# Prompt rows merged before the sample rows, and the row tiles around LayerNorm in another order

## What was changed

1. The prompt heads' places in phases 2 and 3 are closer together, so that the last is done at unit 9 of phase 3. Behind unit 11 come the RMSNorm steps of tiles 0 and 1, behind unit 12 their merge transposes, and then the last `select` of the sample rows.
2. The first half of tile 0's w_o products is begun before the sample rows are normed; the sample rows' transposes follow, then the second half, the sample products, and tile 1's products last.
3. LayerNorms go in the order of tiles 0, 2, 1. Before the dense FFN, `gate_and_up` runs two steps on the 128 columns of tile 0 and does their other 160 columns later. After the dense FFN, the transposes of each tile stand between the first projection units, and the projection order starts with k and v of tile 0.
4. The slots of layer 1's projection weights and of its cache units are permuted to follow that order.
5. The expert sum starts from alpha times `x_tok` and not from zero, and the last LayerNorm works on it in place.

```diff
@@ -143,10 +143,10 @@
-PROJ_SLOTS = ((2, 3, 4, 5, 6, 0), (0, 6, 1, 2, 3, 4))
+PROJ_SLOTS = ((2, 3, 4, 5, 6, 0), (1, 0, 6, 3, 2, 4))
 WO_SLOTS = ((6, 1), (3, 5))
 CYCLE = ((2, 3, 4, 5, 0, 6, 1), (0, 6, 1, 2, 4, 3, 5))
-UNIT_SLOTS = ((1, 2, 3, 4, 5), (5, 0, 6, 1, 2))
+UNIT_SLOTS = ((1, 2, 3, 4, 5), (5, 1, 0, 6, 2))
 WORK_SLOTS = ((5, 6, 0), (2, 3, 4))
 DENSE_CHUNKS = [(c, min(FPC, FF // P - FPC * c)) for c in range(-(-FF // CH))]
 DENSE_F = FF // P
...
@@ -156,8 +156,10 @@
 MOE_F = FFE // P
 
 KV_CHUNKS = (1, 2, 4, 5)
-PROJ_STEPS = [(c, n) for c in range(5) for n in range(T - 1 if c in KV_CHUNKS else FPC)]
+PROJ_ORDER = (1, 2, 0, 4, 3, 5)
+PROJ_STEPS = [(1, 0), (2, 0), (1, 1), (2, 1)] + [(c, n) for c in (0, 4, 3) for n in range(T - 1 if c in KV_CHUNKS else FPC)]
 PROJ_STEPS += [("sample", None)] + [(5, n) for n in range(T - 1)]
+TILE_ORDER = (0, 2, 1)
 PROJ_UNITS = len(PROJ_STEPS)
 SAMPLE_UNIT = PROJ_STEPS.index(("sample", None))
 PROJ_COPIES = PROJ_UNITS + len(KV_CHUNKS) - 1
...
@@ -182,9 +184,10 @@
 UNITS = 4 * NU
 POSITIONS = 9
 HEAD_PLACES = {"score": [(0, 1), (0, 3), (0, 6), (0, 9), (0, 12), (1, 8), (1, 11), (2, 7)] +
-               [(2, 10), (2, 12), (3, 1), (3, 3), (3, 5), (3, 7), (3, 9), (3, 11)],
+               [(2, 9), (2, 11), (3, 0), (3, 1), (3, 3), (3, 4), (3, 6), (3, 7)],
                "probs": [(0, 4), (0, 7), (0, 10), (1, 0), (1, 3), (1, 11), (2, 1), (2, 10)] +
-               [(2, 12), (3, 1), (3, 3), (3, 5), (3, 7), (3, 9), (3, 11), (3, 12)]}
+               [(2, 12), (3, 0), (3, 2), (3, 3), (3, 5), (3, 6), (3, 8), (3, 9)]}
+RMS_PLACE = (3, 11)
 
 
 def attention_order():
...
@@ -206,13 +209,18 @@
                     turned = heads[0]
             if phase in (1, 2) and n == 0:
                 steps.append(("weigh", phase - 1))
+            if (phase, n) == RMS_PLACE:
+                steps += [("rms", t) for t in range(T - 1)]
         if phase < 2:
             steps += [("new_keys", g), ("take_scores", g)]
         else:
             if phase == 2:
                 steps += [("turn", 1, 0), ("turn", 1, 1)]
+            if phase == 3:
+                steps += [("merge", t) for t in range(T - 1)]
             steps.append(("select", g))
-    return steps + [("sum", turned)]
+    assert turned is None
+    return steps
 
 
 ORDER = attention_order()
...
@@ -225,7 +233,7 @@
 HEAD_ORDER = [(1, h) for h in range(HEADS)] + [(0, h) for h in range(HEADS)]
-UNITS_OF = {"key": 4, "probs": 1}
+UNITS_OF = {"key": 4, "probs": 1, "merge": 2}
 UNIT_AT, ATT_UNITS = {}, 0
 for _step in ORDER:
     UNIT_AT[_step] = ATT_UNITS
...
@@ -555,7 +563,7 @@
         for L in range(LAYERS):
             w_in = ins["w_in"][L].rearrange("(k p) f -> p k f", p=P)
-            for c in range(6):
+            for c in PROJ_ORDER:
                 chunk((L, "proj", c), PROJ_SLOTS[L][c], w_in[:, :, c * CH:(c + 1) * CH], KD,
                       (proj_done, PROJ_UNITS * L + last_use(c)))
             w_o = ins["w_o"][L].rearrange("(k p) f -> p k f", p=P)
...
@@ -803,7 +811,7 @@
                         spill_load(n, e, i)
             for t, dst in enumerate((y_p[0, 0:P, :], y_p[0, P:SEQ, :], y_s.rearrange("b t d -> (b t) d"))):
                 sp.wait_ge(ln_done, 2 * T * LAYERS - T + t + 1)
-                sp.dma_start(dst, x_tok[0:ROWS[t], t, :]).then_inc(stored_y, 16)
+                sp.dma_start(dst, o_or_acc[0:ROWS[t], t, :]).then_inc(stored_y, 16)
             sp.wait_ge(stored_y, 16 * T)
 
         @block.gpsimd
...
@@ -859,25 +867,36 @@
                     last = pe.transpose(o, src, ident[0:src.shape[0], 0:src.shape[0]])
                 last.then_inc(tp_full, 1)
 
-            def token_to_feature(u, src):
-
-                for t, ready in enumerate(src):
-                    ready(t)
-                    r = ROWS[t]
-                    for g in range(2):
-                        transpose_unit(u + 2 * t + g, [src_tok[0:r, t, (4 * g + j) * P:(4 * g + j + 1) * P] for j in range(4)],
-                                       lambda b: [b[:, j * r:(j + 1) * r] for j in range(4)])
+            def tile_to_feature(u, i, t):
+
+                rows_to_feature(u + 2 * i, t)
+
+            def rows_to_feature(u, t):
+
+                r = ROWS[t]
+                for g in range(2):
+                    transpose_unit(u + g, [src_tok[0:r, t, (4 * g + j) * P:(4 * g + j + 1) * P] for j in range(4)],
+                                   lambda b: [b[:, j * r:(j + 1) * r] for j in range(4)])
+
+            def normed_tile(L, name, base, i):
+
+                pe.wait_ge(ln_done, base + i + 1)
+                tile_to_feature(tp_at[L, name], i, TILE_ORDER[i])
 
             pe.wait_ge(ident_in, 16)
             pe.wait_ge(x_in, 48)
             src_tok = x_tok
-            token_to_feature(0, [lambda t: None] * T)
+            for t in range(T):
+                tile_to_feature(0, t, t)
             for L in range(LAYERS):
 
-                pe.wait_ge(tp_free, tp_at[L, "k"])
+                if L == 0:
+                    pe.wait_ge(tp_free, tp_at[L, "k"])
                 for unit, (c, n) in enumerate(PROJ_STEPS, PROJ_UNITS * L):
-                    if L == 1 and unit - PROJ_UNITS * L < 6:
-                        pe.wait_ge(ffn_added, 6)
+                    if L and unit - PROJ_UNITS < 3:
+                        normed_tile(0, "ffn", T, unit - PROJ_UNITS)
+                        pe.wait_ge(tp_free, tp_at[0, "ffn"] + (2 if unit - PROJ_UNITS < 2 else 6))
+                        pe.wait_ge(ffn_added, 2 if unit - PROJ_UNITS < 2 else 6)
                     if unit >= 6:
                         pe.wait_ge(proj_free, copied_after(unit - 6))
                     b = bank(2 + unit % 6)
...
@@ -1046,21 +1065,29 @@
                         turn(step[1], step[2])
                     elif step[0] == "value":
                         value_unit(step[1], step[2])
+                    elif step[0] == "merge":
+                        src_tok = o_or_acc
+                        pe.wait_ge(rms_scaled, T * L + step[1] + 1)
+                        rows_to_feature(units + UNIT_AT[step], step[1])
                     elif step[0] == "select":
                         select(step[1])
+
+                w_o = [None, None]
+
+                def w_o_rows(t, c):
+                    w_o[c] = w = arrived(pe, (L, "wo", c))
+                    b = bank(2 + 2 * t + c)
+                    for k in range(KD):
+                        last = pe.matmul(b, qT[:, k, t * P:t * P + P], w[:, k, :], start=k == 0, stop=k == KD - 1)
+                    last.then_inc(wo_done, 1)
+
+                pe.wait_ge(tp_free, units + UNIT_AT["merge", 0] + 2)
+                w_o_rows(0, 0)
+                pe.wait_ge(rms_scaled, T * L + T)
+                rows_to_feature(tp_at[L, "merge"], T - 1)
+                w_o_rows(0, 1)
+                pe.wait_ge(tp_free, tp_at[L, "mix"])
                 pe.wait_ge(d_ocopied, OUTS * (L + 1))
-
-                src_tok = o_or_acc
-                token_to_feature(tp_at[L, "merge"], [lambda t: pe.wait_ge(rms_scaled, T * L + t + 1)] * T)
-
-                pe.wait_ge(tp_free, tp_at[L, "mix"])
-                w_o = [arrived(pe, (L, "wo", c)) for c in range(2)]
-                for t in range(T - 1):
-                    for c, w in enumerate(w_o):
-                        b = bank(2 + 2 * t + c)
-                        for k in range(KD):
-                            last = pe.matmul(b, qT[:, k, t * P:t * P + P], w[:, k, :], start=k == 0, stop=k == KD - 1)
-                        last.then_inc(wo_done, 1)
                 for k in range(KD // 2):
                     for c, w in enumerate(w_o):
                         for part in range(2):
...
@@ -1068,23 +1095,38 @@
                             last = pe.matmul(bank(6)[quarter(c, part), :], qT[:, at, SEQ:TOK], w[:, at, :],
                                              start=k == 0, stop=k == KD // 2 - 1)
                 last.then_inc(wo_done, 1)
+                for c in range(2):
+                    w_o_rows(1, c)
                 src_tok = x_tok
-                token_to_feature(tp_at[L, "mix"], [lambda t: pe.wait_ge(ln_done, 2 * T * L + t + 1)] * T)
-                pe.wait_ge(tp_free, tp_at[L, "mix"] + 6)
-                pe.wait_ge(wo_added, 6 * (L + 1))
+                for i in range(2):
+                    normed_tile(L, "mix", 2 * T * L, i)
+                if L == 1:
+                    normed_tile(L, "mix", 2 * T * L, 2)
+                    pe.wait_ge(tp_free, tp_at[L, "mix"] + 6)
+                    pe.wait_ge(wo_added, 6 * (L + 1))
                 if L == 0:
 
+                    def gate_and_up(f, weights, cols):
+                        for a, w in enumerate(weights):
+                            j = f % FPC
+                            for k in range(KD):
+                                last = pe.matmul(bank(2 + 2 * (f % 2) + a)[:, cols], w[:, k, j * P:(j + 1) * P],
```

(129 more changed lines are left out.)

3 lines of the change are left out of this document (1 added, 2 removed).

## The computation

```python
for layer in range(2):                    # xp: 256 prompt rows, xs: 32 sample rows
    h = x @ w_in[layer]                   # q_a k_a v_a q_b k_b v_b, 512 columns each
    o_a = dilated window attention        # 8 heads of 64; samples also read their window cache
    o_b = stick-breaking attention        # 8 heads of 64; samples also read 1024 cached keys
    out = concat(rms_norm(o_a), rms_norm(o_b)) @ w_o[layer]
    x = layer_norm(alpha * x + out)
    ffn = swiglu(x) if layer == 0 else top-2-of-8 expert swiglu(x)
    x = layer_norm(alpha * x + ffn)
# returned: both x, the new keys and values, the shifted window caches
```

## Where the time went without the edit

| What | us |
|---|---|
| median of 3 runs (lowest to highest) | 2086.6 (2079.86 to 2087.76) |
| the profiled execution | 2085.5 |
| its span | 2083.7 |
| PE busy / DVE busy / ACT busy | 1894.3 (91%) / 679.5 (33%) / 299.4 (14%) |
| granted TensorE clock, mean | 0.95 |
| layer 1: last `head_sum` product, first w_o product, first router product | 918.01, 936.21, 979.60 |
| w_o products of the prompt rows, layer 1 | 29.18 |

### One profiled run, no edit

One profiled execution on the slowest core, in us unless ns is written; L12 is line 12 of the kernel. 1 busy time (PEld: TensorE's weight loads), 2 busy tenths in 40 slices (PEclk: granted clock), 3 DMA queues, 4 the chain that ended last, 5 costly groups with the idle time before them and its releaser, 6 DMA issues.

```text
span 2083.7 us, 23595 instructions
## 1 busy us (share of the span) xinstructions
PE 1894.3 (91%) x9394; PEld 887.7 (43%) x9394; DVE 679.5 (33%) x1058; ACT 299.4 (14%) x661; POOL 45.0 (2%) x88
## 2 busy tenths in 40 slices
PE   8998778999998998778899999999999999899993
PEld 5555334777435565234333343333333433333341
DVE  0155643434112155644412224123131243213125
ACT  0056231000000066240000100000000000001000
POOL 0020000000000020000000000000000000000000
PEclk9999778999999999788799999999999999999997
DMA  7497976899989297975289987498868997999992
GB/s 286 148 303 249 305 226 249 302 371 351 384 312 292 87 300 250 309 231 212 92 309 346 384 333 280 179 393 307 303 249 307 395 393 287 395 389 391 349 393 85
DMA packets 240561, 610.81 MB, mean 293 GB/s; under 512 B 13506, under 2 KB 16578, under 8 KB 237378
## 3 DMA queue, kind: packets, MB, share of 16 engines
q1 hardware_dynamic: 236482, 537.70, 71.8%
q0 software_dynamic: 3968, 71.57, 9.1%
HBM read 603.33 MB, written 72.74 MB: 324 GB/s over the span
## 4 chain that ended last, share of the span: by engine, by line
PE 81%; DVE 8%; DMA 4%; ACT 3%; issue 2%; SPq 1%; DVEq 0%; ACTq 0%
PE psum L1171 25%; PE psum L1182 13%; PE psum L1085 8%; PE psum L894 5%; PE psum L859 5%; PE psum L1102 4%; PE psum L896 3%; PE psum L1062 3%; PE psum L961 2%; DMA ring<-in_we_gate 2%; PE psum L1017 2%; PE psum L1189 2%; PE psum L1149 2%; PE psum L1162 1%; SPq L759 1%
## 5 line engine op out<-in xcount | busy, mean ns | idle before, releaser
L1171 PE MATMUL psum<-ring,kv_or_h 128*64 128x512 f32 (+1 forms) x3072 | 594.4, 544 | 12.2 <-DMA ring<-in_we_gate 6.1
L1171 PEld LDWEIGHTS psum<-ring,kv_or_h 128*64 128x64 f32 x3072 | 228.3, 138 | 367.4 <-issue 341.0
L1182 PE MATMUL psum<-ring,kv_or_h 128*64 128x512 f32 x1344 | 298.3, 598 | 16.7 <-ACT kv_or_h L1429 11.3
L1790 DVE TENSOR_SCALAR q_or_o<-q_or_o 128x512 f32<-128x512 f32 (+1 forms) x48 | 18.9, 394 | 572.6 <-ACT q_or_o L1422 572.6
L1182 PEld LDWEIGHTS psum<-ring,kv_or_h 128*64 128x64 f32 x1344 | 95.0, 137 | 195.7 <-issue 177.2
L1085 PE MATMUL psum<-xT,ring 128*128 128x288 f32 x704 | 173.2, 410 | 0.4 <-ACT xT L1277 0.4
L859 PE MATMUL psum<-ident,ring 128*128 128x128 f32 (+1 forms) x952 | 132.4, 285 | 22.9 <-ACT ring L1266 15.8
L1085 PEld LDWEIGHTS psum<-xT,ring 128*128 128x128 f32 x704 | 135.1, 192 | 38.2 <-ACT xT L1277 0.5
L1791 DVE RECIPROCAL q_or_o<-q_or_o 128x512 f32<-128x512 f32 (+1 forms) x48 | 141.8, 2953 | 1.6
L1266 ACT COPY ring<-psum 128x512 f32<-128x512 f32 (+1 forms) x240 | 122.4, 580 | 106.2 <-PE psum L859 105.9
L859 PEld LDWEIGHTS psum<-ident,ring 128*128 128x128 f32 (+1 forms) x952 | 104.4, 143 | 77.7 <-issue 36.6
(11 more groups left out here) (220 smaller groups left out, 1244.0 us busy)
## 6 DMA issues: line engine op xcount, KB each, us to landing
ring<-in_we_gate SPq DMA_DIRECT2D x56, 2048.0 KB, 14.4
ring<-in_we_up SPq DMA_DIRECT2D x56, 2048.0 KB, 16.8
ring<-in_we_down SPq DMA_DIRECT2D x56, 2048.0 KB, 17.7
ring<-in_cache_sb_k SPq DMA_DIRECT2D x128, 256.0 KB, 4.5
ring<-in_cache_sb_v SPq DMA_DIRECT2D x128, 256.0 KB, 4.2
out<-in_cache_swa_k POOLq DMA_DIRECT2D x16, 2040.0 KB, 11.1
out<-in_cache_swa_v POOLq DMA_DIRECT2D x16, 2040.0 KB, 11.8
ring<-in_w_in SPq DMA_DIRECT2D x12, 2048.0 KB, 20.6
```

The source lines that it names most:

```text
L1171: last = pe.matmul(b[BT * h:BT * h + BT, 0:width], x[:, k % FPC, k // FPC, :], moving, start=k == 0, stop=k == KD - 1)
L1182: last = pe.matmul(b[BT * h:BT * h + BT, :], hT_of[:, j, half, :], f[:, h * CH:(h + 1) * CH], start=first and half == 0 and j == 0, stop=f ...
```

## A guess before measuring

The prediction took TensorE as the bounding engine, idle at four handovers. Savings of 18 + 4 + 2.5 + 8 + 3.5 = 36 us, less 8 us for packed heads, gave net 28 us: 2059 us, range 2043 to 2077.

## Timing with the edit

Change in run time: -1.0%.

The new kernel takes 2061.52 us (median of 4 runs, 2056.76 to 2064.83); the kernel before, timed beside it, 2083.66 us (2079.86 to 2087.76). The ratio is 0.9896 with a 95% interval of 0.9866 to 0.9925: 22 us or 1.0% faster, inside the predicted range and 2.5 us above the predicted time. The profiled executions lie further apart, 2083.7 and 2055.0 us of span, since the profiled run of the new kernel was the fastest of its four. The gains read from that pair of traces therefore add up to more than 22 us.

A forecast was written before the change was run, and what follows sets the result against it.

The forecast's parts named there:

- the norm chain ahead of w_o: Attention to w_o: two values and one norm chain of about 5 us remain; 9 us saved per layer, 18 in all.
- the step after the dense FFN: Layer 1's projections: two projection units of tile 0 (7 us each) hide tile 1's LayerNorm; 8 us saved.
- the packed heads: Prompt heads' tighter spacing: TensorE waits perhaps 0.5 us for each of some 16 heads; 8 us lost.
- Before the dense FFN and the router: LayerNorms after w_o: tiles 0 and 2 normed under tile 1's products; about 4 us saved before the FFN, 2.5 before the router.
- The tail: Last LayerNorm at the kernel's end: three adds in the VectorE chain go; 3.5 us saved.
- The strongest other way: Packed heads stall TensorE 1 us or more each, transfers hold the expert stage: 2090 us; slower had chance 0.03.

## Afterwards

### Why the prediction was right, and which of its steps were not

The forecast was 28 us faster, 2059 us; measured were 22 us, 2061.5 us. The direction, the places and most of the mechanism were right. That the time came within 2.5 us is in part luck. Three terms missed: the norm chain ahead of w_o was put 5.5 us too high and the step after the dense FFN 4.4 us, and against them stood 8 us of loss for the packed heads that didn't come. And the forecast counted from 2086.6 us, where the kernel before, timed beside the new one, took 2083.66 us.

**The main cause.** TensorE stood idle at the handovers of a layer, waiting for norms on VectorE and ScalarE, and the change puts products under them. The largest part is the handover from attention to w_o: from the last head's sum to the first w_o product it took 18.2 us in each layer and now takes 11.8 and 12.1 us. What does it is the first w_o quarter (7 to 8 us) running while the sample rows are normed: when w_o was made to wait for them again, and nothing else was changed, the handover took 17.5 us in both layers, with 5.6 us of norm and transposes in plain sight, and the kernel 2068.2 us, 6.7 us more. The second part is the order of the LayerNorms: with the tiles back in order 0, 1, 2 and all three transposed before the next stage, the kernel took 2070.4 us, 8.9 us more. The third is the last LayerNorm without its three adds: 34.6 to 36.4 us from the experts' last down products to the end, against 38.4. This last part is read from the traces; no run undid it. Together 6.7, 8.9 and 2 to 3.8 make 18 to 19 of the 22 us. The rest is of the size of the 4.3 us that layer 0's heads became shorter, whose cause is open (below).

**The norm chain ahead of w_o: expected 9 us saved in each layer, measured 6.4 and 6.1.** The step that failed, a term put 5.5 us too high over both layers, took two values and one norm chain of about 5 us for all that precedes w_o. The trace has both prompt tiles' squares, a table load of 1.28 us, their merge transposes and the last select product one after the other ahead of it: 12 us. Layer 0 still gained 10.7 us ahead of w_o, since the heads before the handover also became shorter, 57.1 instead of 61.4 us, and the granted clock differs there. In the kernel before it was at half (1.2 GHz) from 250 to 270 us; in the new one its mean was 0.69 and 0.83:

```profile
250.00:260.00 10.00, 8.53 (x36) 0.50 0.76 263
260.00:270.00 10.00, 8.48 (x33) 0.50 0.77 223
```

```profile
250.00:260.00 10.00, 8.11 (x40) 0.69 0.78 261
260.00:270.00 10.00, 8.47 (x50) 0.83 0.85 260
```

(First the kernel before, then the new one: window, length, TensorE busy, instructions, granted clock, DMA share, GB/s.) This is no chance of one execution: the kernel before with six window copies left out showed 0.50 in the same 20 us and the same 61.4 us, and all six profiled executions of the new kernel and its variants took 56.1 to 57.1 us. So these 4.3 us came with the change, and no term of the forecast has them. Which part of it brings them no run isolates; it isn't the packing, as with the heads at their old places and the rest as changed the clock was at full from 270 to 290 us, and the heads took 56.4 us. In layer 1 the heads took 58.5 us before and 58.5 us after, but 54.5 us in the old code without the six copies, so there up to 4 us hang on the execution. The Trainium skill (TensorE: Matmul & The Clock Gate, What's actually happening) has the clock at one of two levels, 1.2 or 2.4 GHz, by how busy TensorE has lately been; the trace agrees, with head units of eight products at 1.86 us where 0.50 was granted and 0.99 us at 1.00.

**The packed heads: expected 8 us lost, measured about none.** With the heads at their old, wider places, and the prompt norms only behind the last value unit, the kernel took 2061.05 us against 2061.5. These executions spread by 16 and 8 us, so the better witness is the stretch from the third reciprocal to w_o, 68.7 and 72.7 us in the two layers with the old places and 68.9 and 70.6 us with the packed ones: no loss of 4 us in either. The trace shows that the packed heads do wait for VectorE and ScalarE, 10.4 us for two heads and three value units. But two value units (2 us) are then left to run under the norm chain, so it is likely that the packing hides what it costs. The waits that the forecast feared are there; the net loss of 8 us is not, and this covers most of what the norm chain fell short.

**Before the dense FFN and the router: expected 4 and 2.5 us, measured 3.8 and 3.2.** The reasoning, that two tiles are normed under the last tile's products, held: the sample products (3.57 us, expected 3.7) moved ahead of the last tile, and the last tile's LayerNorm is the only one left in the open.

**After the dense FFN: expected 8 us, measured 3.6.** The failed step is that two projection units of 7 us hide tile 1's LayerNorm and only transposes remain in the open. TensorE was ready for the first unit, but its input wasn't: ScalarE took the three square roots in a row before it copied anything, and the third belongs to tile 1. So TensorE stood idle for 4.5 us, mostly for a number that tile 0's projection doesn't use. With that root put behind tile 0's copies the gap was 1.6 us, and the kernel took 2056.6 us, 4.9 us less by the medians (the intervals overlap). So 2.9 of the missing 4.4 us are this order on ScalarE. Another 3 us went with a lower clock, and only in some executions: behind the gap the first 16 products took 10.06 us at a granted clock of 0.71, and 10.11, 7.13 and 7.13 us in three other executions with the same gap of 4.5 us. In one of the two with 7.13 us the whole stage took 188.9 instead of 191.8 us; in the other 191.0 us, as its first 16 down products were slow (9.26 instead of 7.13 us). The Trainium skill (PSUM — Partial Sum Buffer, Engine vs sequencer instructions) has ScalarE's queue as strictly first in, first out; the trace agrees, the copies start within 0.1 us of the end of that root.

**The tail: expected 3.5 us, measured 2.0 in the profiled pair and 2.9 to 3.8 in five other executions with the new tail.** From the experts' last down products to the end it took 38.4 us in two executions of the old code. In the profiled one of the new kernel the last scatter products took 1.94 to 2.00 us instead of 1.15, at the lower clock.

**The strongest other way, stalled heads and an expert stage that gives nothing on,** didn't come. The expert stage began 27.6 us sooner and was still 27.5 us ahead at its first long load (1351.69 against 1379.19 us, 21.8 and 21.7 us long). What did come and wasn't foreseen lies in the dense FFN. Its gate and up products run beside 22 window copies with the DMA engines at a share of about 1, and the down weights are held up by them: 57 us from issue to landing with all copies, 25 us in the new kernel and 23 us in the old one without the last six. In two of five profiled executions of the new kernel and its variants with all copies, TensorE waited 7.8 and 9.7 us for the first of them; in that of the kernel before, it didn't. Without six of the copies the new kernel took 2056.6 us and the old one 2082.8 us, a lead of 26 us where it is 22 us with them. That this wait costs the new kernel its few missing microseconds is likely and not proved, since the intervals overlap; nor does it explain the spread of 8 to 10 us, as the expert stage alone varied by 6.6 us between the profiled executions.

### What to carry to other kernels

At a handover, look for the piece of the next stage that needs the least: here one quarter of w_o needs a single tile and covers the norm of the last rows. When the order of tiles is changed on one engine, read the program of every other engine that takes part, since one instruction of an in-order engine that serves the last tile holds up the first (2.9 us here). And when a stage is moved forward, check what its loads run beside: the room that they had was part of the old timing. Last, profile the same code more than once before a few microseconds of a stage are put down to an edit: here one stretch differed by 4 us, and one group of products by 3 us, between executions.

### What the hardware showed that was not expected

- The same idle gap didn't always bring the lower clock. Behind a gap of 4.5 us after the FFN, 16 projection products took 10.06 and 10.11 us in two executions and 7.13 us in two others. Ahead of the 128-column steps a gap of about 4.5 us was followed by 64 products in 9.86, 9.91, 8.93 and 9.94 us in the same four, and a gap of 2.0 us, with tile 1's root behind tile 0's copies, by 7.34 us. One of the two fast ones behind the FFN, from the chain of waits of the run in which w_o waited for the sample rows, 611 to 640 us:

```profile
610.58 2.59 PE psum L1144 x6
...
617.63 7.13 PE psum L913 x16
```

- In layer 1 the same instructions of TensorE, VectorE and ScalarE took 76.7 us in one execution and 72.7 us in another (with six DRAM copies fewer much earlier), while layer 0's same stretch took 79.6 us in both.
- Two bulk streams on different queues slow each other: the six 2 MB copies left out brought the median landing time of 2 MB of down weights from 57 to 25 us (new kernel) and 23 us (old one). With all copies it was 56 to 65 us. The median doesn't tell whether TensorE had to wait: it did at 59.9 and 65.0 us, and didn't at 60.6 us.
